# One Trainium2 core, a hybrid decoder layer in f32: the recurrence in chunks of 64 tokens instead of 32

## The chip, the cores and the metric

The kernel runs as one program on one core of a Trainium2 chip. The metric is device time in microseconds (us) from launch to end; lower is better. Engines are named as the profile names them: PE is TensorE's matmuls and PEld its weight loads, DVE is VectorE, ACT is ScalarE, POOL is GpSimd, SP is SyncE, which here only issues DMAs. Each engine works through its own queue in order and the engines meet at semaphores.

## The reference

One decoder layer over 2048 tokens of width 1024, all in f32. Half of the token mixer is an RWKV-7 recurrence with 8 heads of 64:

```python
def step(state, inp):                      # state: (v, k) per head
    sa = einsum('bhvk,bhk->bhv', state, a_t)
    state = state * w_t + sa[..., None] * b_t + v_t[..., None] * k_t
    y_t = einsum('bhvk,bhk->bhv', state, r_t)
    ...
y = (y - mean) * rsqrt(var + GN_EPS) * ln_x_w + ln_x_b       # over the 64 of a head
out = (y + bonus) * g
```

Around it stand an input projection (1024 to 2304 columns) with token shift, decay, gates and a normalised key, a second half of causal pooling, an output projection, norms, and a gated feed-forward layer of width 2816 with a short convolution.

## The kernel before

The program has three stages. **Project** (`phase_project`, four blocks of 512 tokens) computes the projection as triples of f32r products (L133 to L135), the elementwise work, and the operands a, b, k, r of the recurrence, each scaled by the cumulated decay. It stores them feature-major to DRAM, one scratch tensor each, in runs of 512 tokens (2 KB), and v and a also token-major (`vT`, `aT`; for `aT` PE turns 16 blocks of 128x128 per block of tokens, L899, and ACT copies them out of PSUM, L595). It also forms the products b.a inside chunks of 32 tokens (`ab`), from which DVE begins to solve the inverses of unit triangular 32x32 matrices for the first two blocks.

**Recur** (`phase_recur`) is the part that the change is about. It walks 16 tiles of 128 tokens (`iterations`), software-pipelined over the index i: tile i passes through the recurrence, tile i+1 is prepared, tile i+2 is loaded and its products of b and k with a and r (`grams`) are made, tile i-1 gets its outputs, tile i-2 its group norm, tile i-3 its scale, bonus and gate. A tile has CH = 4 chunks of C = 32 tokens, and heads stand in four pairs, so a unit is a chunk of a pair. Per unit the preparation forms z = X(am v) and w = X a (`z0_products`, `z`, `w_products`), where X is the 32x32 inverse. The recurrence itself is then, four times per tile, one after another:

- `from_state` (L1673): u = z + w S in PSUM, four products with K = 128 rows, since the two heads of a pair are laid block-diagonally;
- `read_u` (ACT, L1402): u to SBUF;
- `to_state` (L1681): S += b u + k v, eight products;
- `advance` (DVE, L1553, L1556, L1559): adds to the state and, after every second chunk, multiplies by the decay.

Between these links PE has other groups in its queue: transposes of b and k (`bk_transposes`, L1706), outputs (`from_r` L1694, `from_uv` L1702), the turn of a finished y (L1781), `z0_products` (L1729), `w_products` (L1747), `grams` (L1717) and `z` (L1666). POOL copies b and k into a zeroed operand of twice the size (L1353), and SP issues 18 DMAs an iteration. DVE still has to solve the inverses of the last two blocks of tokens; it does so in slices between its other work (`gap`, L1509 and L1511).

What sets the order is the code alone: the body of an iteration lists the groups engine by engine, and a group that reads another engine's result starts with a semaphore wait. Two PSUM banks (6 and 7) are used in turn for whatever is copied out by ACT.

**Mix and feed-forward** (from about 838 us on) starts its first output products in the last three iterations of the recurrence. It is not touched.

How the chip takes one product can be seen in `from_state`:

```python
for j in range(PAIRS):
    last = nc.tensor.matmul(ubank[p][urows(c4 % 2), c4 // 2, j, :], w[p][:, j, c4, :], st[p][c4][:, j, :],
                            start=False, stop=True, skip_group_check=True)
```

Four products are written, and the profile shows eight matmuls and eight weight loads: an f32 product is two passes. (A transpose is one pass.) Which part of the array a product uses follows from partitions: the rows are the partitions of its operands, the columns the partitions of its result in PSUM. `w[:, j, c4, :]` takes all 128 rows and 64 columns.

## Time and profile before

| | |
|---|---|
| three runs | 2324.08, 2328.8, 2337.22 us; median 2328.8 us |
| profiled execution | span 2329.1 us (its own time is shown only as this span) |
| PE, PEld busy | 96%, 78% |
| DVE, ACT, POOL busy | 75%, 49%, 44% |
| mean granted TensorE clock | 0.987 of full speed |
| input projection and its elementwise work | 0 to about 548 us |
| recurrence, sixteen iterations | 568.4 to 832.1 us |

The page says for each engine how long it was busy. Busy time of PE is an upper bound, as the ends of matmuls are modelled and overlap: what a group of matmuls costs is read from the distance between its start and the start of the next group. "Idle before" says how long an engine stood before an instruction, and what ended that; "issue" is idle time for which the profile shows no cause. [...]

### The profile page before, as it was taken

How to read it: one execution, taken by the hardware profiler on the slowest of the kernel's cores; microseconds unless marked ns; L12 is line 12 of the kernel's file. 1: busy time of each engine (PE TensorE's matmuls, PEld its weight loads, DVE VectorE, ACT ScalarE, POOL GpSimd, SP SyncE). 2: the span in 40 equal slices, each digit the busy share in tenths (PEclk: the TensorE clock that was granted, in tenths of full speed). 3: DMA queues.
4: the chain of work that ended last, by engine and by line, in shares of the span. 5: the costliest groups of instructions: out<-in, count | busy, mean ns of one | idle time of the engine just before them, and what ended most of it. 6: DMA issues, size and time to landing. Idle time of an engine off the chain costs nothing.

```text
span 2329.1 us, 43634 instructions
## 1 busy us (share of the span) xinstructions
PE 2231.0 (96%) x16652; PEld 1816.6 (78%) x16652; DVE 1756.5 (75%) x1910; ACT 1141.8 (49%) x1795; POOL 1025.4 (44%) x726
## 2 busy tenths in 40 slices
PE   7999999996999979998999999999999999999998
PEld 6777777775878768887888888788788888887886
DVE  3756798994884466769989999666799898976565
ACT  5646556452445554444444444454554444444543
POOL 4636466571234335535776766100146555541000
PEclk9999999998999989999999999999999999999999
DMA  7364556347567547895434343677733332326774
GB/s 203 93 227 134 178 160 209 106 140 216 154 166 194 144 144 234 268 279 166 153 119 147 121 146 128 217 252 255 237 119 115 104 111 93 113 95 202 247 260 145
DMA packets 435819, 395.61 MB, mean 170 GB/s; under 512 B 59548, under 2 KB 352076, under 8 KB 432332
## 3 DMA queue, kind: packets, MB, share of 16 engines
q1 hardware_dynamic: 407804, 343.06, 47.8%
q10 hardware_dynamic: 27856, 50.34, 6.0%
q8 instruction: 111, 1.82, 0.3%
q14 instruction: 48, 0.39, 0.1%
HBM read 266.97 MB, written 126.35 MB: 169 GB/s over the span
## 4 chain that ended last, share of the span: by engine, by line
PE 55%; DVE 3%; DMA 2%; ACT 1%; issue 1%; SPq 0%; ACTq 0%; POOLq 0%; POOL 0%; DVEq 0%
PE late_bank L133 18%; PE late_bank L134 18%; PE late_bank L135 18%; DVE wt_lo L2906 1%; DMA scratch_a<-p_keep 1%; ACT wt_hi L2727 1%; PE late_bank L2199 1%; DMA o_lo<-scratch_q 0%; DVE wt_lo L2860 0%; DMA p_keep<-in_w_down 0%; DMA raw<-in_w_down 0%; DMA scratch_x<-x_tile 0%; DMA p_keep<-scratch_td 0%; DVE p_ub L2869 0%; DVE x_tile L2168 0%
## 5 line engine op out<-in xcount | busy, mean ns | idle before, releaser
L133 PE MATMUL late_bank<-o_hi,wt_hi 128*128 128x512 f32 x1232 | 481.3, 391 | 8.0 <-DVE o_lo L2962 3.3
L134 PE MATMUL late_bank<-o_lo,wt_hi 128*128 128x512 f32 x1232 | 480.7, 390 | 0.0
L135 PE MATMUL late_bank<-o_hi,wt_lo 128*128 128x512 f32 x1232 | 480.6, 390 | 0.0
L431 POOL TENSOR_TENSOR p_w_lo<-p_w_raw,p_w_hi 128x1024 fp32r<-128x1024 f32 x72 | 190.4, 2645 | 221.2 <-ACT p_w_hi L502 221.2
L133 PEld LDWEIGHTS late_bank<-o_hi,wt_hi 128*128 128x128 f32 x1232 | 232.0, 188 | 58.7 <-issue 7.2
L135 PEld LDWEIGHTS late_bank<-o_hi,wt_lo 128*128 128x128 f32 x1232 | 232.1, 188 | 48.8
L134 PEld LDWEIGHTS late_bank<-o_lo,wt_hi 128*128 128x128 f32 x1232 | 232.0, 188 | 47.8
L2597 POOL TENSOR_TENSOR tsum<-raw 128x512 f32<-128x512 f32 x43 | 106.2, 2469 | 358.5 <-DVE p_ub L2947 179.4
L133 PE MATMUL p_ppr<-p_hT_hi,p_w_hi 128*128 128x512 f32 x576 | 233.4, 405 | 0.2 <-ACT p_ring L513 0.2
L133 PE MATMUL late_bank<-wt_hi 128*128 128x512 f32 x572 | 223.2, 390 | 7.2 <-DVE wt_lo L2906 6.6
L135 PE MATMUL p_ppr<-p_hT_hi,p_w_lo 128*128 128x512 f32 x576 | 226.6, 393 | 0.0
L134 PE MATMUL p_ppr<-p_hT_lo,p_w_hi 128*128 128x512 f32 x576 | 226.5, 393 | 0.0
L135 PE MATMUL late_bank<-wt_hi,wt_lo 128*128 128x512 f32 x572 | 222.6, 389 | 0.0
L134 PE MATMUL late_bank<-wt_lo,wt_hi 128*128 128x512 f32 x572 | 222.6, 389 | 0.0
L2674 ACT ACTIVATE wt_hi<-tsum 128x512 fp32r<-128x512 f32 x172 | 107.4, 627 | 169.3 <-PE late_bank L135 165.2
L2906 DVE TENSOR_TENSOR wt_lo<-raw,wt_hi 128x1024 fp32r<-128x1024 f32 x96 | 121.3, 1265 | 90.9 <-ACT wt_hi L2727 90.5
L2869 DVE TENSOR_TENSOR p_ub<-late_bank,p_ub 128x512 f32<-128x512 f32 x220 | 150.2, 683 | 34.6 <-PE late_bank L135 33.3
L2860 DVE TENSOR_TENSOR wt_lo<-raw,wt_hi 128x512 fp32r<-128x512 f32 x130 | 153.5, 1181 | 28.8 <-ACT wt_hi L2674 28.7
L2727 ACT ACTIVATE wt_hi<-raw 128x1024 fp32r<-128x1024 f32 x96 | 101.6, 1061 | 116.0 <-PE late_bank L135 96.9
L2860 DVE TENSOR_TENSOR wt_lo<-tsum,wt_hi 128x512 fp32r<-128x512 f32 x173 | 153.3, 887 | 1.8 <-ACT wt_hi L2674 0.6
L133 PEld LDWEIGHTS p_ppr<-p_hT_hi,p_w_hi 128*128 128x128 f32 x576 | 109.2, 190 | 36.3 <-issue 12.7
L133 PEld LDWEIGHTS late_bank<-wt_hi 128*128 128x128 f32 x572 | 107.4, 188 | 32.4 <-issue 6.4
(328 smaller groups left out, 4679.3 us busy)
## 6 DMA issues: line engine op xcount, KB each, us to landing
raw<-in_w_up SPq DMA_DIRECT2D x88, 512.0 KB, 5.1
p_w_raw<-in_w_in SPq DMA_DIRECT2D x72, 512.0 KB, 3.9
scratch_a<-p_keep SPq DMA_DIRECT2D x22, 1280.0 KB, 4.5
raw<-scratch_a SPq DMA_DIRECT2D x96, 256.0 KB, 3.0
raw<-scratch_td SPq DMA_DIRECT2D x52, 256.0 KB, 3.7
p_keep<-scratch_a SPq DMA_DIRECT2D x47, 256.0 KB, 2.9
scratch_a<-p_keep SPq DMA_DIRECT2D x44, 256.0 KB, 2.0
raw<-in_w_down SPq DMA_DIRECT2D x44, 256.0 KB, 4.1
```

Of the source, the lines that this page charges most:

```text
L133: nc.tensor.matmul(out, lhs_hi, rhs_hi, start=start, stop=False, skip_group_check=again)
L134: nc.tensor.matmul(out, lhs_hi, rhs_lo, start=False, stop=False, skip_group_check=again)
L135: return nc.tensor.matmul(out, lhs_lo, rhs_hi, start=False, stop=stop, skip_group_check=again)
L431: nc.gpsimd.tensor_tensor(w_lo[i][:, :, :], w_raw[i][:, :, :], w_hi[i][:, :, :].bitcast(F32), ALU.subtract).then_inc(s_wl, 1)
L2199: last = nc.tensor.transpose(bank[:, 4 + 2 * p + k // 4, (k % 4) * P:(k % 4 + 1) * P], hx[p][:, k * P:(k + 1) * P], ident[:, :])
L2597: nc.gpsimd.tensor_tensor(T1, B12, B11, ALU.subtract).then_inc(s_t, 1)
L2674: nc.scalar.activation(wt_hi[:, ph, :, :], weights(p, ph), ACT.Copy).then_inc(s_uh, 1)
L2727: nc.scalar.activation(dn_hi[r], dn_raw[r], ACT.Copy).then_inc(s_dh, 1)
L2860: nc.vector.tensor_tensor(wt_lo[:, ph, :, :], weights(p, ph), wt_hi[:, ph, :, :].bitcast(F32), ALU.subtract).then_inc(s_ul, 1)
L2869: nc.vector.tensor_tensor(dst, bank[:, b, :], src, ALU.add).then_inc(s_cd, 1)
L2906: nc.vector.tensor_tensor(dn_lo[r], dn_raw[r], dn_hi[r].bitcast(F32), ALU.subtract).then_inc(s_dl, 1)
```

## The change

The recurrence now goes in chunks of L = 64 tokens, two per tile, so there are two serial steps where there were four.

- u is no longer z + w S with a prepared w = X a. Instead p = am v + a S is gathered in PSUM (`z` writes am v, `from_state` adds a S), ACT copies p of all eight heads at once (`take_p`), PE multiplies by the 64x64 inverse (`inverse`), and ACT copies u of all eight heads at once (`take_u`). So `w_products`, `aT` and its turning in the project stage, and `z0` go.
- The 64x64 inverse is built from two 32x32 inverses and a corner: `corner` (l21 = b.a between the two halves), `corner_right` (m1 = l21 X1), `corner_left` (X2 m1). It needs a DVE transpose of the upper inverse (`x1u`), second copies of the 32x32 blocks (`xd`, eight more small DMAs a tile) and three more copies by ACT.
- b and k lie compact: for each chunk of 64 tokens, one half of a 128-column operand is b and the other k. The project stage stores them so, two DMAs each, in runs of 64 tokens (256 B); a, r, bonus and gate are stored in runs of 128 tokens (512 B). POOL's copies into the zeroed operand go, and so does the block-diagonal layout: `from_state` and all products of b, k, a, r now use 64 rows per head.
- `grams` are made in iteration i for tile i+1 (before: i+2), in two parts with three masks of 512 columns instead of two of 1024 by DVE.
- POOL takes two elementwise steps of the group norm from DVE. DVE's slices of the solution are spread over five iterations per block instead of four.
- SP issues 17 DMAs an iteration (18 before), 12 of them for the inverse blocks (4 before).

The core of the diff:

```diff
+L = 2 * C
+HEADS = 2 * PAIRS
...
 def store_rk(b):
-    for key, at, ready, done in (("rt", R0, s_rt, s_rst), ("kt", K0, s_kt, s_kst)):
-        sp.wait_ge(ready, ONE + b + 1)
-        sp.dma_start(scr[key][:, :, bass.ds(b * TB, TB)], um[:, at:at + PAIRS, :]).then_inc(done, 16)
+    sp.wait_ge(s_rt, ONE + b + 1)
+    sp.dma_start(kind("ar", b, 1), tokens(um[:, R0:R0 + PAIRS, :])).then_inc(s_rst, 16)
+    sp.wait_ge(s_kt, ONE + b + 1)
+    for c in range(2):
+        sp.dma_start(chunk_kind(b, c, 1 - c), chunks(um[:, K0:K0 + PAIRS, :], c)).then_inc(s_kst, 16)
...
 def small(b, pair):
-    if pair == 0 and b > 0:
-        pe.wait_ge(s_abr, ONE + b)
-        rows(dec, [pm[:, g, :] for g in range(TT)], s_atn)
...
+def from_state(c2):
+    pe.wait_ge(s_z, ONE + i * 2 + c2 + 1)
...
+    for j in range(PAIRS):
+        for h in range(2):
+            last = nc.tensor.matmul(pbank[urows(c2), h, j, :], ar[now][half(h), j, 0, c2 * L:c2 * L + L],
+                                    st[p][c2][half(h), j, :], start=False, stop=True, skip_group_check=True)
+    last.then_inc(s_as, 1)
+def inverse(c2):
+    pe.wait_ge(s_p, ONE + i * 2 + c2 + 1)
+    for h in range(2):
+        for j in range(PAIRS):
+            u = h * PAIRS + j
+            last = nc.tensor.matmul(ubank[urows(c2), h, j, :], xt[now][urows(c2), u, :], pz[urows(c2), u, :],
+                                    start=True, stop=True, skip_group_check=True)
+    last.then_inc(s_xp, 1)
+def to_state(c2):
+    pe.wait_ge(s_u, ONE + i * 2 + c2 + 1)
+    for h in range(2):
+        for j in range(PAIRS):
+            last = nc.tensor.matmul(bank[half(h), SB, j * H:(j + 1) * H], bkt[p][:, c2, j * P + h * H:j * P + h * H + H],
+                                    uv[now][:, c2, h * PAIRS + j, :], start=True, stop=True)
+    last.then_inc(s_s, 1)
+def z(c2):
...
+    for h in range(2):
+        for j in range(PAIRS):
+            last = nc.tensor.matmul(pbank[urows(c2), h, j, :], am[q][vrows(c2), h, j, :], uv[nxt][vrows(c2), c2, h * PAIRS + j, :],
+                                    start=j == 0, stop=True, skip_group_check=True)
...
+def corner_left(h):
...
+    for j in range(PAIRS):
+        for c2 in range(2):
+            at = (h * PAIRS + j) * C
+            last = nc.tensor.matmul(bank[quad(c2, 0), ROT[t], at:at + C], x1u[quad(c2, h), j, :], m1[quad(c2, h), j, :],
+                                    start=True, stop=True)
+def grams_r(c2, second, done):
+    for j in range(PAIRS):
+        for h in range(2):
+            last = nc.tensor.matmul(gbank(second)[:, h, j, :], kinds[half(h), j, c2, :],
+                                    ar[nxt][half(h), j, 1, c2 * L:c2 * L + L], start=True, stop=True)
...
+def take_p(c2):
+    act.wait_ge(s_as, ONE + i * 2 + c2 + 1)
+    nc.scalar.activation(pz[urows(c2), :, :].rearrange("s (h j) v -> s h j v", h=2), pbank[urows(c2)], ACT.Copy).then_inc(s_p, 1)
```

In these, `urows(c)` are partitions 64c to 64c+63, `vrows(c)` the other half, `half(h)` the half of head h, and `quad(c, h)` 32 partitions.

PE's queue in the middle of an iteration before, from the second chunk's `from_state` to the third chunk's `to_state` (st01 is the state before the second chunk, uv and bkt the operands of `to_state`, p2_ark1 those of `from_uv`; the count of a row is of products, of which f32 ones are two passes):

```order
L1673 MATMUL late_bank<-p2_st01,w0 64x64 x4
L1706 MATMUL late_bank<-p2_ident,bk1 128x128 x4
L1681 MATMUL late_bank<-p2_uv2,bkt0 64x64 x8
L1702 MATMUL late_bank<-p2_uv1,p2_ark1 32x64 x32
L1706 MATMUL late_bank<-p2_ident,bk1 128x128 x4
L1673 MATMUL late_bank<-p2_st02,w0 64x64 x4
L1706 MATMUL late_bank<-p2_ident,bk1 128x128 x4
L1681 MATMUL late_bank<-p2_uv2,bkt0 64x64 x8
```

And now, the middle of an iteration from `corner` of the next tile over the first chunk's `to_state` to the second chunk's `inverse` (L1639 `corner`, L1618 `to_state`, L1670 and L1677 the grams, L1634 transposes, L1601 `from_state`, L1701 `from_uv`, L1645 `corner_right`, L1610 `inverse`):

```order
L1639 MATMUL late_bank<-bk1,ar1 32x32 x16
L1618 MATMUL late_bank<-p2_uv0,bkt0 64x64 x8
L1670 MATMUL late_bank<-ar1,bk1 64x64 x16
L1677 MATMUL late_bank<-ar1,bk1 128x64 x8
L1634 MATMUL late_bank<-p2_ident,bk1 128x128 x4
L1601 MATMUL late_bank<-p2_st01,first_ar 64x64 x8
L1701 MATMUL late_bank<-p2_uv3,p2_ark0 64x64 x16
L1645 MATMUL late_bank<-xd1,l21 32x32 x16
L1610 MATMUL late_bank<-p2_pz,xt0 64x64 x8
```

Between two links of the recurrence stood one short group before; now there are up to three longer ones, and a link is twice as many products.

On DVE, the stretch from the first to the second state update of an iteration during the solution, before (L1553 and L1556 with L1559 the updates, L1565 a mask, L1509 and L1511 a slice of the solution):

```order
L1553 TENSOR_TENSOR p2_st01<-late_bank,p2_st00 128x256
L1565 TENSOR_TENSOR p2_ark1<-late_bank,p2_causal 128x1024
L1509 TENSOR_TENSOR p2_prod<-p2_inv 128x30
L1511 TENSOR_TENSOR p2_inv<-p2_inv,p2_prod 128x30
L1556 TENSOR_TENSOR p2_sumst<-late_bank,p2_st01 128x256
L1559 TENSOR_TENSOR p2_st02<-p2_sumst,chunk_decay 128x256
```

And now (L1493 with L1495 the update, L1538 a sum for the norm, L1499 masks, L1458 and L1460 the solution):

```order
L1493 TENSOR_TENSOR p2_sumst<-late_bank,p2_st10 128x256
L1495 TENSOR_TENSOR p2_st11<-p2_sumst,chunk_decay 128x256
L1538 TENSOR_REDUCE p2_stat1<-p2_squares 128x8
L1499 TENSOR_TENSOR am0<-late_bank,p2_strict 128x512
L1499 TENSOR_TENSOR p2_ark0<-late_bank,p2_causal 128x512
L1458 TENSOR_TENSOR prod<-solve 128x84
L1460 TENSOR_TENSOR solve<-solve,prod 128x28x3
L1548 RECIPROCAL p2_stat1<-p2_stat1 128x8
L1458 TENSOR_TENSOR prod<-solve 128x108
L1460 TENSOR_TENSOR solve<-solve,prod 128x27x4
L1493 TENSOR_TENSOR p2_sumst<-late_bank,p2_st11 128x256
```

The masks of the next tile and two slices of the solution now stand between the two updates, and three slices ahead of the first.

## Rows read from the trace of the kernel before

**Rows 1.** Windows: length, busy of PE, PEld, DVE, ACT, POOL, clock, DMA share, GB/s.
```profile
568.37:832.13 263.76, 240.82 (x6568) 207.59 (x6565) 172.97 (x335) 132.05 (x300) 84.06 (x138) 0.98 0.59 160
617.04:632.46 15.42, 15.39 (x440) 13.35 (x436) 12.24 (x27) 8.60 (x20) 2.56 (x2) 1.00 0.44 128
```

**Rows 2.** Timeline of PE, one iteration: start, length, line, operands, passes.
```profile
617.04 0.68 PE L1673 MATMUL late_bank<-p_st,p_w 128*64 128x64 f32 x8
617.65 0.66 PE L1706 MATMUL late_bank<-p_ident,first_bk 128*128 128x128 f32 x4
618.24 0.69 PE L1681 MATMUL late_bank<-p_uv,p_bkt 128*64 128x64 f32 x16
618.85 0.65 PE L1694 MATMUL late_bank<-p_st,p_ar 64*32 64x64 f32 x32
619.43 0.66 PE L1781 MATMUL late_bank<-p_ident,p_y 128*128 128x128 f32 x4
...
621.83 1.10 PE L1702 MATMUL late_bank<-p_uv,p_ark 128*32 128x64 f32 x64
622.86 0.66 PE L1706 MATMUL late_bank<-p_ident,first_bk 128*128 128x128 f32 x4
...
628.77 1.13 PE L1747 MATMUL late_bank<-xt,atm 32*64 32x32 f32 x64
629.84 1.62 PE L1717 MATMUL late_bank<-ar,bk 128*64 128x64 f32 x48
631.38 1.15 PE L1666 MATMUL late_bank<-p_z,xt 64*64 64x64 f32 x32
```

**Rows 3.** Timeline of PE, where two groups in different columns meet.
```profile
627.01 0.50 PE L1673 MATMUL late_bank<-p_st,p_w 128*64 128x64 f32 x5
627.30 0.27 PE L1717 MATMUL late_bank<-ar,bk 128*64 128x64 f32 x1
627.35 0.22 PE L1673 MATMUL late_bank<-p_st,p_w 128*64 128x64 f32 x1
```

**Rows 4.** Weight loads by line: count, busy us, mean ns of one, idle before.
```profile
L1702 PEld LDWEIGHTS late_bank<-p_uv,p_ark 128*32 128x32 f32 x960 | 14.1, 110 | 2.0 <-issue 1.0
L1747 PEld LDWEIGHTS late_bank<-xt,p_atm 32*64 32x64 f32 x512 | 8.4, 133 | 0.6
L133 PEld LDWEIGHTS late_bank<-o_hi,wt_hi 128*128 128x128 f32 x1232 | 232.0, 188 | 58.7 <-issue 7.2
```

**Rows 5.** Waits of PE in the sixteen iterations: total us, times, longest.
```profile
PE late_bank L1673 <- DVE p_st L1553: 7.2, 4, 3.7
PE late_bank L1706 <- ACT p_mo L1446: 5.1, 5, 1.6
PE late_bank L1681 <- ACT p_uv L1402: 3.4, 5, 1.5
```

**Rows 6.** Groups by line in the sixteen iterations, columns as in rows 4.
```profile
L1509 DVE TENSOR_TENSOR p_prod<-p_inv 128x30 f32<-128x30 f32 (+14 forms) x60 | 23.7, 396 | 0.9
L1556 DVE TENSOR_TENSOR p_sumst<-late_bank,p_st 128x256 f32<-128x256 f32 x32 | 13.6, 425 | 39.0 <-PE late_bank L1681 38.7
L1392 ACT ACTIVATE p_bkt<-late_bank 128x512 f32<-128x512 f32 x32 | 18.8, 590 | 2.5 <-PE late_bank L1706 2.5
L1369 POOL TENSOR_TENSOR p_mo<-p_mo,p_gate 128x512 f32<-128x512 f32 x13 | 18.5, 1426 | 1.0
```

**Rows 7.** Timeline of PE in the project stage, the turning of a and what follows.
```profile
159.94 1.91 PE L899 MATMUL p_pm<-p_ident,p_dec 128*128 128x128 f32 x16
161.60 0.48 PE L133 MATMUL p_ppr<-p_hT_hi,p_w_hi 128*128 128x512 f32 x1
```

**Rows 8.** Timeline, start of the recurrence: PE and SP's queue.
```profile
557.18 1.11 PE L1706 MATMUL late_bank<-p_ident,first_bk 128*128 128x128 f32 x4 [4.01 <-DMA p_lnb<-in_ln_x_b]
559.00 1.91 SPq L1222 DMA_DIRECT2D xt<-scratch_inv  x4
```

**Rows 9.** Timeline of PE, the last y's turn, after the recurrence.
```profile
848.86 0.66 PE L1781 MATMUL late_bank<-p_ident,p_y 128*128 128x128 f32 x4 [1.94 <-DVE p_y L1627]
```

More of the change, by code:

```diff
@@ L77, in constants @@
     p = np.arange(P)[:, None]
-    t = np.arange(C)[None, :]
-    s = p % C
     parts = {
@@ L652, in _ @@
                             high_w(n + WB)
-                        if f == 1 and b > 0:
-                            a_rows(b - 1, [pm[:, g, :] for g in range(TT)])
                         if f == 2:
@@ L1670, in from_state @@
-                    def from_state(c4):
-                        pe.wait_ge(s_sn, ONE + i * CH + c4)
-                        for j in range(PAIRS):
-                            last = nc.tensor.matmul(ubank[p][urows(c4 % 2), c4 // 2, j, :], w[p][:, j, c4, :], st[p][c4][:, j, :],
-                                                    start=False, stop=True, skip_group_check=True)
-                        last.then_inc(s_p1, 1)
-                    def to_state(c4):
-                        pe.wait_ge(s_u, ONE + i * CH + c4 + 1)
-                        for j in range(PAIRS):
-                            for h2 in range(2):
-                                last = nc.tensor.matmul(bank[half(h2), SB, j * H:(j + 1) * H], bkt[p][:, j * CH + c4, half(h2)], now[:, c4, j, :],
-                                                        start=True, stop=True)
-                        last.then_inc(s_s, 1)
@@ new lines, in transposed, with corner @@
+                    def transposed(c2):
+                        return lambda o, j: nc.tensor.transpose(o[:, j * P:(j + 1) * P], kinds[:, j, c2, :], ident[:, :])
+                    def corner(o, u):
+                        h, c2, j = u % 2, u // 2 % 2, u // 4
+                        return nc.tensor.matmul(o[quad(c2, h), j * C:(j + 1) * C], ar[nxt][half(h), j, 0, c2 * L + C:c2 * L + L],
+                                                kinds[half(h), j, c2, c2 * L:c2 * L + C], start=True, stop=True)
@@ new lines, in grams_first @@
+                    def grams_first():
+                        pe.wait_ge(s_gm, ONE + 3 * (i + 1))
+                        for j in range(PAIRS):
+                            for c2 in range(2):
+                                for h in range(2):
+                                    last = nc.tensor.matmul(gbank(False)[vrows(c2), h, j, :], kinds[half(h), j, c2, (1 - c2) * L:(2 - c2) * L],
+                                                            ar[nxt][half(h), j, 0, c2 * L:c2 * L + L], start=True, stop=True)
+                        grams_r(0, True, s_ga)
@@ L1791, in body @@
                     if a2:
-                        bk_transposes(2)
+                        wait_read(pe, i, "l21")
+                        turn("m1", corner_right, 2 * HEADS)
                     if b:
-                        from_state(2)
-                    if a2:
-                        bk_transposes(3)
-                    if b:
-                        to_state(2)
+                        inverse(1)
                     if o:
@@ L1801, in body @@
                     if a2:
-                        z0_products()
+                        corner_left(0)
                     if b:
-                        from_state(3)
-                    if a1:
-                        grams(0)
-                    if b:
-                        to_state(3)
-                    if a2:
-                        w_products()
-                    if a1:
-                        for j in range(1, PAIRS):
-                            grams(j)
-                    if a2:
-                        wait_read(pe, i, "z0")
-                        z()
+                        to_state(1)
+                    if a2:
+                        corner_left(1)
+                        grams_second()
+                        if b:
+                            pe.wait_ge(s_u, ONE + i * 2 + 2)
+                        z(0)
+                        z(1)
                     if i == N:
```

734 lines of the change are left out of this document (325 added, 409 removed).

## The prediction

> **What bounds the kernel now.** The page comes first: in the table above PE is busy for 96% of the span, and every other engine is well below. The windows come next [rows 1]: the sixteen iterations take 263.76 us, 16.5 each, and PE is busy for 240.8 of them at a mean clock of 0.98. In a quiet iteration (617.04 to 632.46) PE is busy for 15.39 of 15.42 us. The timeline of that iteration [rows 2] shows group behind group without a hole: the serial recurrence hides completely behind the preparation of the next tile, and the iteration is as long as its matmuls. The waits [rows 5] explain most of the 23 us in which PE stood: 7.2 for DVE's state (3.7 of it once, in the first iteration, where DVE waits to begin the solution), 5.1 for the slot of `mo`, 3.4 for u; some 7 us remain without such a cause, 0.4 an iteration. So the question is whether the new iteration has fewer microseconds of matmuls. That there are two links instead of four matters only if PE then stands.
>
> **What a pass costs.** Rows 2 hold the price. `from_uv` is 64 passes over four column quarters in 1.03 us (621.83 to 622.86), `from_r` 32 such passes in 0.58. The difference, 32 passes or 8 per quarter, is 0.45: 57 ns for a pass of 64 moving columns in its part of the columns, and 0.13 for a group's start. This fits the others: `z`, 16 passes in each column half, 1.08 (59 ns each); the 48 of L1717, 24 per half, 1.54; `from_state` 8 in one half, 0.61; `to_state` 16 in two halves, also 0.61; a group of four transposes 0.59, 115 ns each. So time on PE is passes per column part times 57 ns, plus about 0.14 a group. Groups in different columns run into each other for some three passes [rows 3], 0.17 us. What the trace doesn't show is two products of 64 rows each in the same columns, one in the upper and one in the lower rows. `w_products` comes nearest: K = 32, four row groups, two column halves, 64 passes in 1.07, 15 ns a pass, so 29 ns per column half. By the loads of each shape a weight load grows from 110 to 133 to 188 ns for 32, 64 and 128 columns [rows 4], 0.8 ns a column, some 53 ns for 64. A column half in which loads of 53 ns come every 29 has two at once, in different rows. I take from this that row halves overlap; the other reading, that a load is hidden and 29 ns is just half of 57 because only 32 columns move, is the rival that costs.
>
> **The change on PE, an iteration.** Passes and price, with row halves overlapping: `from_state` 2x16 at 28.5 ns, 0.91 (before 4x8 at 57: 1.82). `inverse` 2x16, all in one quadrant, at 57: 1.82, new. `to_state` 2x16, heads now outer, so eight passes in one half and then eight in the other, at 57: 1.82 (the same product count as a tile had in 4x16 at 28.5). `z` 2x16 in one quadrant each: 1.82 (`z` and `z0` before: 64 at 28.5, also 1.82). First grams 32 in four quadrants: 0.46. The grams with r, 2x16 passes with 128 weight columns: as dear as a transposing pass, 115, halved by the row halves: 1.82. `from_uv` 32 at 28.5: 0.91; `from_r` the same: 0.91. Twelve transposes (twenty before): 1.38. `corner` and `corner_right` 2x32 of 32 columns at 14.7: 0.94; `corner_left` 32 at about 14.7: 0.47. Sum 13.3. Nineteen groups begin with a wait or a change of shape, at 0.14: 2.7. Three seams overlap, 0.17 each: -0.5. Together 15.4 us, against 15.4 before. The change takes away `w_products`, half the `from_state` passes' price and eight transposes, and it spends the same on `inverse`, the corner and orders that leave a column half empty. The number of passes hardly moves: 440 in rows 1, 428 now.
>
> **What PE waits for.** I walk an iteration from `from_state(0)` at 0, with 0.03 us from PE to ACT and 0.1 from ACT to PE as the timeline has it, and 0.6 for a copy of 512 columns [rows 6] (a copy's price goes by columns, not partitions). p is copied at 0.7 to 1.3, behind it t0 to 1.9; PE turns t0 and y until 1.8, `inverse(0)` to 2.9, `from_r`, `corner` to 4.0; u is copied by 3.6, so `to_state(0)` runs without a wait to 5.1. DVE adds and scales (0.43 each [rows 6]) by 6.1; `from_state(1)` comes only at 7.1. Then the first holes: `corner_right` needs bank 7, which ACT frees after p(1) and t1 at 9.1, 0.3 late; `corner_left` needs m1, which ACT copies behind u(1), 0.4 late. The second update is done by 14.3, the grams, `z` and `z` last to 16. So 0.6 of waits, the 0.7 less 0.1 where I rounded up. DVE was busy for 12.2 us in the iteration of rows 1, which is one of the solution; it loses two updates, half a mask, two norm steps and two of eight slices, gains a transpose and stays under 16. A slice is about 1 us (60 instructions of L1509 in 23.7 us [rows 6], as many of its partner L1511, in 54 slices), and three stand ahead of the first update: DVE is through by about 4.0, the update may start at 5.2. ACT has 132.05 / 16 = 8.3 us an iteration and gets no more: four copies of p and u, two of b and k and five small ones for four of u, four of b and k, z and four of w. POOL gives up eight copies and takes two elementwise steps of 1.4 us [rows 6]. SP issues 17 DMAs at about 0.5 us (1.91 for four [rows 8]), 8.5 us. The wait for the slot of `mo` goes (two buffers); those for u and the state are now the 0.6.
>
> An iteration is then 15.4 + 0.6 + 0.4 without a cause = 16.4, against 16.5: the sixteen are about 1.4 us shorter in all (263.8 - 16 x 16.4). The unknown is PE's 15.4: if seams cost nothing extra it is 14.3, if the corner groups and `corner_left` go at 28.5 it is 16.8. That is -18 to +21 us over 15 iterations.
>
> **Outside the loop.** In the project stage PE no longer turns a: 16 transposes in 1.66 us [rows 7], in three blocks; and 1.75 by the same rate after the last: -6.7. PE is busy throughout there, so this is taken in full; nothing lies beside it that could hide it. The stores of b and k now go in 256 B runs, the others in 512 B runs instead of 2 KB: up to 8 us more DMA time a block, of which I let nothing reach PE; between 0 and +6. [...]
>
> Start of the recurrence: PE first waits for the last parameter [rows 8]; in SP's queue these now stand behind 12 inverse and 2 v loads, 7 us, where 4 loads stood behind them. Against this POOL's building of the first operand goes, and the preparation is one iteration shorter by its grams. I take +1.5, between -3 and +5. The first iteration's wait for the solution's inputs stays.
>
> End: the last y now passes through POOL twice, in whose queue a part of `w_lo` and two steps of `mo` of 1.4 us [rows 6] stand; PE waits 1.94 for the last y already [rows 9]. I take +3, between 0 and +6.
>
> Sum: 2329.1 - 1.4 - 6.7 + 1.5 + 3 = 2325.5, say 2325. The profiled span is 0.3 us above the median of the three runs, so no shift is made.
>
> **Rivals.** *Row halves take turns* (slower). If two products in the same columns and different rows follow each other, `from_state` costs 0.91 more, the first grams 0.46, the grams with r up to 1.85 (nothing if their weight load hides): 1.4 to 3.2 an iteration. At 2.3, less 0.3 of holes that they fill, it is 2.0 x 15 = +30: 2355. For it: 29 ns in `w_products` is exactly half of 57. Against it: the load times [rows 4]. It decides from 1 us an iteration on. [...]
>
> *PE queues further ahead than three passes* (faster). Then the two heads' halves of `to_state` and the two of `z` overlap as if interleaved: -0.9 and -0.9, of which waits take back 0.5: -1.3 x 15 = -20: 2305. For it: in rows 3 the younger group starts with older passes pending. Against: it starts only after five of eight.
>
> *DVE's slices make the state late.* In the eight full iterations of the solution the first update slips by 1 us over its slack: +8, 2333. For it: the one real wait of PE now is for this state [rows 5]. Against: 1 us of slack in the walk.
>
> **How the numbers follow.** Forecast 0.45, row halves in turn 0.25, queueing ahead 0.22, late state 0.08. A measurement tells 0.5%, about 12 us, from no change. The forecast's own range is 2305 to 2345; a third of it lies below 2317, an eighth above 2341. Faster: 0.15 + 0.19 + 0.01 = 0.35. Slower: 0.05 + 0.21 + 0.03 = 0.29. Same 0.36. With both neighbours, 2295 to 2358.
>
> **What would show it.** In the windows of the changed kernel, PE busy in nearly the whole of an iteration of 16 to 17 us. `from_state`, 16 passes, about 0.6 us to the next group: right; 1.05: the first rival. `inverse` about 1.05 and `to_state` 1.0; `to_state` at 0.6 is the second. Waits before `corner_right` and `corner_left` of a few tenths. `L899` with 64 passes fewer. I am wrong in kind if PE stands for more than 2 us an iteration, or if the clock of the loop falls well below 0.98: then latency, not matmuls, is the bound.

## The result: 58 us slower, and the profile after

The changed kernel takes 2387.5 us (median of four runs, 2383.0 to 2400.9) against 2329.5 (2324.1 to 2337.2): a ratio of 1.026, 95% interval 1.022 to 1.030. Forecast were 2325, range 2295 to 2358. Its profiled execution took 2400.9 with a span of 2399.1; it is 13 us above the median, so what follows explains 70 us of span, of which the median shows 58.

The windows of the changed kernel: project stage; first DMA of the recurrence to the first `from_state`; the sixteen iterations; an iteration at full clock; one that was at half clock for two thirds; the end; the rest. Columns as in [rows 1].

```profile
0.00:576.37 576.37, 511.41 (x3168) 385.18 (x3168) 396.85 (x400) 290.92 (x440) 291.17 (x193) 0.95 0.54 151
576.37:602.17 25.80, 12.20 (x197) 10.71 (x197) 4.03 (x8) 2.50 (x6) 1.41 (x4) 0.50 0.54 140
602.17:894.63 292.46, 270.00 (x5558) 246.11 (x5557) 149.64 (x309) 116.17 (x256) 64.56 (x54) 0.82 0.49 139
773.20:788.73 15.53, 14.64 (x368) 13.39 (x366) 9.72 (x23) 7.31 (x17) 4.69 (x4) 1.00 0.77 221
806.93:828.24 21.31, 20.75 (x367) 18.88 (x366) 5.14 (x11) 7.33 (x17) 3.87 (x4) 0.66 0.43 124
894.63:934.64 40.01, 31.26 (x169) 24.83 (x169) 17.70 (x17) 15.80 (x31) 20.22 (x12) 0.84 0.43 132
934.64:2399.10 1464.46, 1437.63 (x6348) 1186.79 (x6348) 1159.49 (x1143) 689.28 (x1000) 619.45 (x368) 0.99 0.53 172
```

The same stretches of the kernel before; its iterations are in [rows 1].

```profile
0.00:549.14 549.14, 513.89 (x3232) 391.13 (x3232) 393.71 (x402) 299.20 (x456) 301.39 (x202) 0.99 0.54 167
549.14:568.37 19.23, 13.92 (x272) 12.40 (x273) 5.99 (x7) 4.50 (x9) 5.59 (x11) 0.71 0.57 150
832.13:870.50 38.37, 28.73 (x236) 22.56 (x237) 24.98 (x26) 17.38 (x32) 15.52 (x8) 0.90 0.58 172
870.50:2329.10 1458.60, 1433.63 (x6348) 1182.90 (x6348) 1158.89 (x1143) 688.66 (x1000) 618.87 (x368) 0.99 0.53 173
```

Length against length: project stage +27.2, start of the recurrence +6.6, iterations +28.7 (292.46 against 263.76), end +1.6, rest +5.9. The bound between the first two is SP's first load for the recurrence; by the load of `ident`, which stood third among the constants before (at 553.66) and now stands first, they are +22.7 and +11.1. The rest is no effect of the change: the untouched stage took 1457 to 1465 us in the twelve experiments too. The clock of the iterations is 0.82 where it was 0.98, yet an iteration at full clock takes 15.53, hardly more than the 15.42 of [rows 1]. So the time is not in the matmuls. The rows that answer to [rows 2], one iteration of PE at full clock:

```profile
774.84 1.08 PE L1610 MATMUL late_bank<-p_pz,xt 64*64 64x64 f32 x15
775.82 0.63 PE L1693 MATMUL late_bank<-p_st,first_ar 64*64 64x64 f32 x15
776.38 0.46 PE L1639 MATMUL late_bank<-first_bk,ar 64*32 64x32 f32 x32
776.76 0.97 PE L1618 MATMUL late_bank<-uv,bkt 128*64 128x64 f32 x16
777.66 0.69 PE L1670 MATMUL late_bank<-ar,first_bk 64*64 64x64 f32 x32
778.28 1.11 PE L1677 MATMUL late_bank<-ar,first_bk 64*128 64x64 f32 x16
779.32 0.66 PE L1634 MATMUL late_bank<-p_ident,first_bk 128*128 128x128 f32 x4
779.91 0.68 PE L1601 MATMUL late_bank<-p_st,ar 64*64 64x64 f32 x16
780.52 1.15 PE L1701 MATMUL late_bank<-p_uv,ark 128*64 128x64 f32 x32
782.00 0.45 PE L1645 MATMUL late_bank<-xd,l 32*32 32x32 f32 x32 [0.32 <-ACT bkt L1362]
...
784.55 0.44 PE L1660 MATMUL late_bank<-p_m,x1u 32*32 32x32 f32 x16 [0.56 <-issue]
784.92 0.97 PE L1618 MATMUL late_bank<-uv,bkt 128*64 128x64 f32 x16
```

Start to start, `from_state` (L1601) takes 0.61, the first grams (L1670) 0.62, the grams with r (L1677) 1.04, `to_state` (L1618) 0.90, `inverse` (L1610) 0.9 to 1.0. Two waits stand in it: 0.32 before `corner_right` (L1645) for ACT's copy of the second transposes, and 0.56 before `corner_left` (L1660). The profile calls the second one "issue"; ACT's timeline has the copy of m1 at 784.17, right behind that of u, and `corner_left` starts 0.1 after its end. Iteration by iteration the lengths run 20.5, 20.8, 15.4, 18.9, 15.5, 23.2, 19.9, 19.6, 17.2, 15.5, 18.2, 21.3, 15.5, 16.5, 18.1: four of them at or near 15.5, one of 16.5 with a further wait of 0.9, the other ten with a stretch at half clock, two of these with a wait of 2.5 or 2.6 for DVE's state as well.

One such fall, in windows of 1 us: the first wait is in the first row, the second one in the second and third.

```profile
796.90:797.90 1.00, 0.68 (x44) 0.53 (x38) 0.10 (x1) 0.48 (x1) 0.00 (x0) 1.00 0.20 31
798.90:799.90 1.00, 0.62 (x19) 0.48 (x15) 0.00 (x0) 0.79 (x3) 0.00 (x0) 1.00 1.01 225
799.90:800.90 1.00, 0.82 (x24) 0.81 (x25) 0.20 (x1) 0.76 (x3) 0.42 (x1) 0.92 0.93 359
800.90:801.90 1.00, 1.00 (x17) 0.88 (x17) 0.00 (x0) 0.00 (x0) 0.63 (x1) 0.50 1.02 360
820.00:821.00 1.00, 1.00 (x22) 1.00 (x22) 0.00 (x0) 0.98 (x2) 0.00 (x0) 0.50 0.00 0
```

PE had stood for 0.88 us in all when the clock went from 1.00 to 0.50, and it stayed there for 20 us although PE was busy in every one of them. In all, the loop spends 108 us at half clock, 12 before. In the kernel before the three falls inside the loop come behind 2.0 to 3.7 us of standing (the longest is the first iteration's wait for the state in [rows 5]) and last 3.4 to 6.8 us.

A fall does not follow every time. Leaving out the first iteration, the changed kernel has both waits at full clock in ten iterations, and four of them are followed by a fall.

**The project stage.** ACT in the first block of the changed kernel, with the DMAs that its own queue issues:

```profile
128.83 0.41 ACTq L602 DMA_DIRECT2D scratch_vT<-p_gate  x1
129.28 0.67 ACTq L525 DMA_DIRECT2D scratch_bg<-p_tmp  x1
129.98 12.22 ACTq L683 DMA_DIRECT2D scratch_bk<-p_alpha  x2
142.25 0.21 ACT L520 ACTIVATE p_pin<-p_pin 128x16 f32<-128x16 f32 x1 [13.45 <-issue]
```

And in the kernel before:

```profile
130.56 1.42 ACTq L523 DMA_DIRECT2D scratch_bt<-p_alpha  x1
132.02 0.22 ACT L518 ACTIVATE p_pin<-p_pin 128x16 f32<-128x16 f32 x1 [2.57 <-issue]
```

The same megabyte of b: 1.42 us in ACT's queue in runs of 2 KB, 12.22 in runs of 256 B. A DMA's issue is an instruction of ACT, and nothing else happens there while it lasts; the `hT` copies for the next block come 12 us late, then DVE's, then PE. PE's waits in the project stage, after:

```profile
PE p_ptr L968 <- DVE p_hT_lo L705: 35.9, 4, 12.0
PE p_pm L918 <- ACT p_pin L522: 5.9, 1, 5.9
```

and before:

```profile
PE p_ptr L979 <- DVE p_hT_lo L712: 5.9, 4, 1.7
```

That is 36 us more of waiting in these two. Other waits make 4 to 5 us more, those at L915, which only the kernel before has, make 8.5 less, and 6.7 us of transposes are saved [rows 7]: 25 to 26 us. PE's last work of the stage ends at 571.57 instead of 541.59, 30.0 later; the 4 to 5 us that are left lie in the work itself, whose clock is 0.95 instead of 0.99 over the stage, and were not taken apart.

**The start.** PE waits for `lnb` as in [rows 8], but SP issues it later, at 9.2 us after its first DMA for the recurrence (before 5.5):

```profile
585.61 0.51 SPq L1249 DMA_DIRECT2D p_lnb<-in_ln_x_b  x1
587.93 1.12 PE L1634 MATMUL late_bank<-p_ident,first_bk 128*128 128x128 f32 x4 [16.35 <-DMA p_lnb<-in_ln_x_b]
```

PE begins 11.6 us after that first DMA (before 8.0, at 557.18), and what it prepares then runs wholly at half clock, in 14.2 us (before 11.2, of which 6.6 at half clock).

### The profile page after: what moved, and what is told of

It reads as the page before. It is cut to its first block, busy times and chain, and to the rows that moved or that the text cites. A ratio compares the mean times of both kernels' runs of the same rounds, so it can differ in the third digit from the quotient of the medians.

```text
span 2399.1 us, 40954 instructions
## 1 busy us (share of the span) xinstructions
PE 2262.5 (94%) x15436; PEld 1853.6 (77%) x15436; DVE 1727.7 (72%) x1875; ACT 1114.7 (46%) x1731; POOL 996.8 (42%) x629
## 4 chain that ended last, share of the span: by engine, by line
PE 54%; DMA 3%; DVE 2%; ACT 1%; issue 1%; SPq 1%; POOL 0%; ACTq 0%; POOLq 0%; DVEq 0%
PE late_bank L133 18%; PE late_bank L135 18%; PE late_bank L134 18%; DMA raw<-in_w_up 1%; DMA scratch_a<-p_keep 1%; DVE wt_lo L2855 1%; ACT wt_hi L2676 1%; PE late_bank L2148 0%; DMA raw<-in_w_down 0%; DMA p_keep<-in_w_down 0%; DMA p_keep<-scratch_td 0%; DVE x_tile L2117 0%; SPq L1932 0%; DMA scratch_x<-x_tile 0%; DVE p_ub L2896 0%
## 5 line engine op out<-in xcount | busy, mean ns | idle before, releaser
L133 PEld LDWEIGHTS p_ppr<-p_hT_hi,p_w_hi 128*128 128x128 f32 x576 | 109.2, 190 | 40.2 <-issue 16.8
```

What stands on the lines that cost most here:

```text
L133: nc.tensor.matmul(out, lhs_hi, rhs_hi, start=start, stop=False, skip_group_check=again)
```

## Experiments

Two theories on the project stage and two on the loop were open. For the stage: ACT is held by the issue of its stores, or *traffic* (short runs slow the DMA engines for everybody). For the loop: *short waits take the clock* (0.9 us of standing an iteration is enough), or *a thin array* (nearly all products now use 64 rows and 64 columns or less, and the waits have no part in it).

**SP stores b.**

```diff
-act.wait_ge(s_bt, ONE + b + 1)
-for c in range(2):
-    act.dma_start(chunk_kind(b, c, c), chunks(alpha[:, :, :], c)).then_inc(s_btst, 16)
 def store_rk(b):
     ...
+    sp.wait_ge(s_bt, ONE + b + 1)
+    for c in range(2):
+        sp.dma_start(chunk_kind(b, c, c), chunks(alpha[:, :, :], c)).then_inc(s_btst, 16)
```

> The changed kernel with the two stores of b per block issued by SP (behind those of k) instead of by ACT; same runs of 256 B, same bytes. Theory 'ACT is held': while ACT's queue pushes the 256 B runs out (12 to 13 us per block in the changed kernel) it copies nothing, PE waits for the operands of the next block. Then ACT's idle before L520 (59 us over four blocks) falls under 10, PE's waits at L968 fall from 36 to about 6 us, the project stage ends 20 to 27 us earlier (576.3 to about 552) and the kernel takes about 2363 us. Rival 'traffic': the short runs slow the DMA engines for everybody, whoever issues them; then the waits move to SP's weight loads and the time stays between 2380 and 2390 us.

Measured: 2367.9 us (2364.5 to 2375.3), 19.6 less than the changed kernel; ratio to before 1.017 (1.013 to 1.020). SP's first load for the recurrence comes at 551.81 instead of 576.37. SP is now the one that is held, and PE's wait is down to 10.5 us:

```profile
130.35 11.26 SPq L347 DMA_DIRECT2D scratch_bk<-p_alpha  x2
```

```profile
PE p_ptr L968 <- DVE p_hT_lo L705: 10.5, 4, 4.1
```

The store costs its issuer nearly as much (10.9 to 12.9 us a block). SP can bear it: up to 560 us it still stands for 239.5 us in 42 waits at L336, before its weight loads, for POOL to free their slots (314.2 in 55 in the changed kernel), and ACT's waits for these loads are 19.6 us in eight instead of 21.3 in eight; "traffic" is refuted: the same runs and bytes, and PE's wait at L968 is 25 us shorter. It stays 5 us above that of the kernel before.

**The kernel before with short runs.** The converse, with nothing else of the change in it:

```diff
-store("bt", alpha[:, :, :], b, s_btst)
+for c in range(2):
+    act.dma_start(scr["bt"][:, :, bass.ds(b * TB, TB)].rearrange("p j (g c t) -> p j g c t", c=2, t=2 * C)[:, :, :, c, :],
+                  alpha[:, :, :].rearrange("p j (g c t) -> p j g c t", c=2, t=2 * C)[:, :, :, c, :]).then_inc(s_btst, 16)
```

The waits for `s_btst` count two DMAs a block accordingly.

> The kernel before with one thing changed: ACT stores b in two DMAs of every second piece of 64 tokens, so in runs of 256 B instead of 2 KB; same bytes, same place in ACT's queue, same scratch layout, k untouched. Theory 'ACT is held': ACT's queue takes 8 to 12 us a block for b where it took 1.4, PE waits 4 to 7 us more at each block boundary, in all +15 to +24 us: about 2350 us. Rival 'not b alone': only together with the other short stores (k, a, r) does it reach PE; then 2330 to 2335 us.

Measured: 2348.0 us (2341.9 to 2350.8) against 2331.3 on the same chip, ratio 1.0065 (1.0045 to 1.0085). ACT's queue and PE's wait:

```profile
130.90 8.64 ACTq L690 DMA_DIRECT2D scratch_bt<-p_alpha  x2
```

```profile
PE p_ptr L981 <- DVE p_hT_lo L714: 26.7, 4, 9.2
```

SP's first load for the recurrence moved from 549.14 to 565.93, +16.8, the same as the whole kernel (+16.6). The run length of one tensor's store, on the queue of an engine that has other work, is worth 17 us here. In the changed kernel, where SP stores k in such runs just ahead of it, b takes 12.2 instead of 8.6 us in this block.

**Links first.**

```diff
-if a2:
-    wait_read(pe, i, "l21")
-    turn("m1", corner_right, 2 * HEADS)
 if b:
     inverse(1)
+if a2:
+    wait_read(pe, i, "l21")
+    turn("m1", corner_right, 2 * HEADS)
 ...
-if a2:
-    corner_left(0)
 if b:
     to_state(1)
 if a2:
+    corner_left(0)
     corner_left(1)
```

> The changed kernel with two swaps in PE's order of an iteration: inverse(1) ahead of corner_right, and to_state(1) ahead of corner_left(0); the same instructions. Each swap should give ACT the time for the copy that PE waits for (0.31 and 0.57 us an iteration). Theory 'short waits take the clock': the TensorE clock of the loop falls to half because PE stands for these 0.9 us in every iteration; then the loop's mean clock rises from 0.81 to above 0.93, and its 295 us come down to 255 to 265: about 2355 us. Rival 'a thin array': the clock falls because nearly every group uses half or a quarter of the array; then the clock stays at 0.78 to 0.85 and only the waits themselves are gained, 13 us at most: 2374 to 2385 us.

Measured: 2366.2 us, but from 2353.5 to 2386.8 in four runs (ratio 1.018, 1.012 to 1.024). The profiled one is the fastest of the four. In it the two waits are gone, and so are the falls behind them; the sixteen iterations:

```profile
602.24:850.99 248.75, 234.02 (x5555) 212.02 (x5555) 148.19 (x306) 115.79 (x256) 64.37 (x54) 0.96 0.57 162
```

A quiet iteration is 14.79 us, and 18 us of the loop are at half clock instead of 108. Behind the start there are three falls: two with waits of 2.5 and 3.5 us for DVE's state, one behind 1.2 us before the grams with r, for which the profile shows no cause. So far "short waits" holds, in this kernel. The runs spread over 33 us, though, and the median gained 21 us where 32 were expected: the clock of the slower three has no trace.

**Waits made in the kernel before**, first two an iteration, then four:

```diff
-bk_transposes(1)
 to_state(1)
+bk_transposes(1)
```

The same swap at `to_state(2)`, and in the second kernel at `to_state(0)` and (with `grams(0)`) at `to_state(3)` too.

> The kernel before with two swaps in PE's order: to_state(1) ahead of the transposes behind from_state(1), and to_state(2) ahead of those before it, so that PE has to wait for ACT's copy of u twice an iteration, about 0.5 us each; the same instructions. Theory 'short waits take the clock': the clock of the recurrence falls from 0.98 to below 0.9, and the loop is 30 to 50 us longer (16 from the waits, the rest from the clock): 2360 to 2380 us. Rival 'a thin array' or a clock that has nothing to do with the waits: clock 0.97 to 0.98, and +12 to +16 us: 2341 to 2346 us.

> The kernel before with a wait of about 0.5 us made at all four links of an iteration (to_state directly behind from_state, four swaps), so PE stands for about 2 us in 17.5. Theory 'standing alone takes the clock, the two waits were too few': the clock of the loop falls below 0.93 and the time is above 2375 us. Rival 'the array must be thin as well, as beside the corner products': clock 0.96 to 0.99, +2 us an iteration and no more: 2350 to 2362 us.

Measured: 2340.1 (ratio 1.003, 1.001 to 1.005) and 2342.7 us (1.005, 1.003 to 1.008). With four, PE waits 64 times for u and the clock does not care:

```profile
562.38:842.40 280.02, 240.54 (x6567) 206.00 (x6564) 172.56 (x334) 133.69 (x299) 85.59 (x138) 0.98 0.55 149
```

```profile
PE late_bank L1681 <- ACT p_uv L1402: 30.9, 64, 1.2
```

39 us of standing in 280, nearly twice as much as in the changed kernel (22 in 292), and no fall behind these waits alone; the one fall in this loop, at 566.6, comes with a wait of 1.6 us for DVE's state. "Short waits take the clock" is false as a rule by itself. The second kernel's time is 7 us below even the rival's range (2350 to 2362): an iteration is 1.0 us longer, not 2, and in its profiled execution the recurrence's first load came at 542.7 instead of 549.1, though the stage is the same in both. What differs from the changed kernel is what PE does around the waits.

**Dense work elsewhere, dense work beside the waits.** Two kernels on the changed one, both waits left as they are:

```diff
 if b:
+    for n in range(8):
+        nc.tensor.transpose(bank[:, SB, PAIRS * H + n % 2 * P:PAIRS * H + n % 2 * P + P], ident[:, :], ident[:, :])
     inverse(0)
```

```diff
-turn("l21", corner, 2 * HEADS)
+turn("l21", blank, PAIRS)
 ...
-turn("m1", corner_right, 2 * HEADS)
+turn("m1", blank, PAIRS)
 ...
+def blank(o, j):
+    return nc.tensor.transpose(o[:, j * P:(j + 1) * P], zero[:, :], ident[:, :])
```

and in each `corner_left` two of these for its 16 passes.

> The changed kernel, with eight more passes of 128 x 128 (transposes of a constant into an unused part of a PSUM bank) ahead of inverse(0) in every iteration: 0.92 us of work more, 6 us away from the two waits, which stay as they are. Theory 'standing beside thin work takes the clock, dense work protects it': the falls become fewer or shorter, the loop's clock rises from 0.81 to above 0.88, and the time is equal or less in spite of 15 us more work: 2370 to 2390 us. Rival 'only the waits count': clock 0.78 to 0.84 and the time goes up by the work, to 2400 us or more.

> The changed kernel, with the three groups of corner products (96 passes of 32 rows by 32 columns) replaced by twelve transposes of 128 x 128 of a zero tile into the same banks, with the same semaphores; the corner of the inverses is left out of the computation (it is zero). A group takes 0.5 to 0.6 us instead of 0.4 to 0.75, so the waits before corner_right and corner_left stay within 0.2 us of what they were. Theory 'thin work beside the waits': the falls behind waits of 0.9 us vanish, the loop's clock rises to 0.92 or more, the loop takes 250 to 265 us instead of 287 to 294, total near 2355 us. Rival 'only the waits count': clock near 0.82, total 2380 to 2392 us.

Measured: 2411.2 us with the eight passes ahead of `inverse(0)`, 24 more than the changed kernel. The loop's clock is 0.85. Of 14 iterations with both waits at full clock seven are followed by a fall, with nothing but these 0.9 us (once 1.2) in the 6 us before. So dense work at another place of the iteration does not protect. With the corner groups replaced: 2374.3 us (2370.2 to 2379.4), 13 less, though an iteration now has 0.3 us more work; this kernel leaves the corner of the inverses out. The waits are the same to a hundredth:

```profile
822.20 0.63 PE L1652 MATMUL late_bank<-p_ident,p_zero 128*128 128x128 f32 x4 [0.33 <-ACT bkt L1365]
824.93 0.41 PE L1652 MATMUL late_bank<-p_ident,p_zero 128*128 128x128 f32 x2 [0.56 <-issue]
```

```profile
603.42:874.09 270.67, 248.51 (x4314) 218.21 (x4314) 147.51 (x306) 116.27 (x257) 63.74 (x55) 0.92 0.53 149
```

From 701 us on, ten iterations (nine of 15.87 us, one of 16.98) pass without a fall, each with both waits; the only fall between 635 us and the end of the loop, at 676.7, comes 5 us behind a wait of 2.3 us for DVE's state. The rest of the half clock is at the start, until 635.7. One trace each, but the counts are far apart. Iterations with both waits at full clock, without the first and without this one behind 2.3 us, and the falls behind the waits:

| kernel | iterations | falls |
|---|---|---|
| changed | 10 | 4 |
| SP stores b | 10 | 3 |
| eight passes ahead of `inverse(0)` | 14 | 7 |
| corner groups replaced | 13 | 0 |

So in this kernel the falls took both: the two waits (without them, in "links first", they are gone), and the corner groups next to them. What it is in these groups is open: they were replaced by 12 transposes of a zero tile for 96 products of 32 rows by 32 columns, so size, number, kind and content of the passes changed together, and no run separates them.

**Three edits together**, SP stores b, links first, and a third: in SP's queue `lnw` and `lnb` go ahead of `spread(0)`, with a wait for the inverse blocks before the first `corner_right`.

> The changed kernel with three edits together: SP stores b (the first experiment), the two links first in PE's order (the third), and in SP's queue the two group-norm parameters ahead of the loads of the inverse blocks at the start of the recurrence (with a wait for those blocks ahead of the first corner_right). Theory 'three independent losses': the gains add up: project stage about 24 us earlier, loop near 250 to 270 us, and the first iteration starts about 5 us sooner after the stage's end (20 instead of 25.5 us): 2320 to 2338 us, equal to the kernel before. Rival 'they hide one another': the clock falls elsewhere and the total stays above 2345 us.

Measured: 2334.8 us (2327.8 to 2346.6), ratio 1.002 (1.000 to 1.004): the three losses are 52.7 of the 58 us. The first two edits gave 19.6 and 21.3 alone, which leaves 11.8 for the third and for what they do together; the third did not run by itself. From the first DMA to the first `from_state` it takes 18.45 us, 7.4 less, still at half clock throughout. The iterations take 260.3 us at a clock of 0.91.

**Alternating orders** on top of these (z over the chunks, `to_state` over the heads, the latter shown):

```diff
-for h in range(2):
-    for j in range(PAIRS):
+for j in range(PAIRS):
+    for h in range(2):
```

> The same three edits, and the products of z and of to_state in an order that alternates: z over the two chunks (different rows and columns of the array), to_state over the two heads (different columns). Theory 'orders that leave a part of the array empty cost their full time': z takes 0.9 us instead of 1.7, each to_state 0.6 instead of 0.9, so 1.4 us an iteration less on PE; the links have slack for most of it: a quiet iteration 13.4 to 13.9 us instead of 14.8, about 15 us less than the kernel with the three edits. Rival 'latency is next': PE then stands for p, u and the state, the clock falls more often, and nothing or less than 5 us is gained.

Measured: 2340.8 us (2327.1 to 2349.3), ratio 1.003 (1.001 to 1.006): nothing gained. `to_state` did go from 0.90 to 0.62 and z from about 1.6 to 1.15, a quiet iteration from 14.79 to 14.12:

```profile
759.24 1.15 PE L1628 MATMUL late_bank<-p_uv,am 64*64 64x64 f32 x32
760.64 0.68 PE L1600 MATMUL late_bank<-p_st,p_ar 64*64 64x64 f32 x16 [0.25 <-PE late_bank L1628]
```

But PE's waits for the state rose from 6.1 to 12.7 us and the loop's clock fell from 0.91 to 0.87. The rival expected was the right one.

**DVE's slices.** First the third slice moved behind the first update, then the slices of each block also begun two places later, so that the first one, too, stands behind the update:

```diff
-gap(2)
 ...
 if b:
     advance(0)
+gap(2)
```

```diff
-part = GAPS * (i % TURNS) + n
-if kb >= BLOCKS or part >= PARTS:
+part = GAPS * (i % TURNS) + n - 2
+if kb >= BLOCKS or not 0 <= part < PARTS:
```

> The three edits of the fifth experiment, and DVE's third slice of the solution moved from ahead of the first state update to behind it. Theory 'DVE's slices make the state late': the waits of PE for p_st (8.3 us in four times in the third experiment) fall to 3 or less, the falls of the clock behind them go too, 5 to 12 us less than without. Rival 'the slices only move': the masks then come late, and PE waits for them instead; no difference beyond 3 us.

> The kernel of the eighth run (three edits and DVE's third slice behind the first update), and the slices of a block begin two places later, so that the first one, which waits for its load, stands behind the first state update of its iteration and not ahead of it. Theory 'DVE waits for the load ahead of the update': PE's waits for p_st fall from 4.0 to under 2 us, the long fall of the clock behind them goes: 2320 to 2330 us against 2334. Rival: the wait moves to the masks behind it, 2331 to 2337 us.

Measured: 2334.4 us for the first, no difference. Its trace shows why; DVE, and PE's wait of 2.3 us for the state:

```profile
658.61 1.23 DVE L1448 TENSOR_TENSOR solve<-solve,above 128x1024 f32<-128x1024 f32 x1 [5.49 <-DMA solve<-scratch_ab]
```

```profile
662.78 0.68 PE L1600 MATMUL late_bank<-p_st,ar 64*64 64x64 f32 x16 [2.28 <-DVE p_st L1494]
```

The first slice of a block waits for its load, and the update stands behind it in DVE's queue; then the clock falls for 27 us. With the slices begun behind the update: 2316.8 us (2309.6 to 2322.2), ratio 0.994 (0.992 to 0.996), faster than the kernel before. The wait for the state is down to 1.1 us, once. That is 18 us less than the run before, more than the 4 to 14 expected: in the trace the fall of 27 us is gone, and the half clock of the start ends at 576.4 instead of 598.7.

**A warm start** on top of that:

```diff
 if i == -1:
+    for n in range(24):
+        nc.tensor.matmul(bank[:, SB, PAIRS * H + n % 2 * P:PAIRS * H + n % 2 * P + P], scr["first_bk"][:, 0, 0, :],
+                         scr["first_bk"][:, 1, 0, :], start=True, stop=True)
     pe.wait_ge(s_par, ONE + 80)
```

> The kernel of the tenth run, with 24 products of 128 x 128 columns (operands already in place, result unused) at the head of PE's queue in the recurrence, in the time in which it waits for its first parameter. Theory 'the loop starts at half clock since PE stood before it': the first iterations run at the full clock about 20 us sooner, 8 to 14 us less than the tenth run: 2310 to 2322 us, and less than the kernel before. Rival 'the first iteration's own waits bring the half clock anyway': no difference beyond 3 us.

Measured: 2313.4 us (2309.9 to 2317.2), ratio 0.994 (0.992 to 0.996). The 3.4 us to the run before are within the spread of both, so the expected 8 to 14 are not shown; the rival ("no difference beyond 3 us") is nearer. The clock does rise at 558.0, but it falls again at 568.2, behind 2.0 us of waits in the first tile's preparation, for 10.2 us. The two rows are its start and its iterations:

```profile
552.70:570.98 18.28, 16.23 (x245) 15.28 (x247) 2.95 (x6) 2.50 (x6) 1.40 (x4) 0.78 0.46 106
570.98:810.10 239.12, 230.91 (x5574) 208.84 (x5574) 157.20 (x310) 116.74 (x257) 63.62 (x55) 0.98 0.62 177
```

The start is at 0.78 of the clock instead of 0.50 without the warm start, and the sixteen iterations take 24.6 us less than those of [rows 1] (this window even ends a group later, at the last `from_uv`).

## Why the prediction was wrong

It put the sum at -4 us and the range at -34 to +29; the medians differ by +58.

- **The stores: the step that failed first.** "I let nothing reach PE; between 0 and +6." I priced DMA time of the engines that move the bytes, and that without a row: none of [rows 1] to [rows 9] holds a store, and no run shows the "8 us more DMA time a block" or the bound of +6. The time in which ACT issues a store was not in the sum at all. Measured: ACT held for 11 to 13 us a block, PE 30 us more behind it; PE's last work of the stage 30.0 us later in place of 6.7 earlier (+0 to +6). The tensor b alone makes 17 (second experiment) to 20 us (first). Short runs do cost DMA time: between 125 and 150 us ACT's queue moved the same 4.19 MB in 8784 packets instead of 2112, and they took 61.1% of the DMA engines' time instead of 47.6%. But the price came through the issuing queue.
- **The clock: the term that failed most.** An iteration was "15.4 + 0.6 + 0.4", all of it at the clock of [rows 1], so -1.4 us for the sixteen; they took 28.7 more. I had taken 0.6 us of waits as a cost of 0.6 us. They were 0.88, and in the profiled run four falls stand behind nothing else. At full clock an iteration is 15.53, 0.9 less than forecast, and sixteen of them are 248 us: the other 44 us go with the half clock and the waits for the state. One sentence was right as a warning: "I am wrong in kind if PE stands for more than 2 us an iteration, or if the clock of the loop falls well below 0.98". It fell to 0.82. But what it went on to say, that latency would then be the bound, is not what the runs show: PE stood for 22 us, 1.4 an iteration, and the rest is work done at half clock. Standing alone does not settle it either: in the kernel before with four waits an iteration, 39 us of it left the clock at 0.98.
- **The start of the recurrence.** "+1.5, between -3 and +5", measured +6.6. Counted from SP's first DMA, `lnb` is issued 3.8 us later than before, and PE starts 3.5 later, less than the 7 that I counted. What I took off against it, a preparation "one iteration shorter by its grams", did not come: the first tile's preparation is 14.2 us long instead of 11.2 and runs at half clock from end to end, which I had left out. With two small loads moved, the stretch is 7.4 shorter.
- **The iteration's matmuls: right, and a little dear.** 15.4 forecast, 14.64 busy at full clock. `from_state` at 0.61, the first grams at 0.62 and the grams with r at 1.04 are what overlapping row halves give, so *row halves take turns* (0.25) is refuted. The "428" passes of the text are a slip: its own groups sum to 364, the trace has 368, and the 15.4 does not use the number. Groups in one quadrant or one column half cost 0.90 instead of the 1.05 that 57 ns and 0.14 a start make; with `inverse` and `to_state` twice each that is 0.6, nearly all of the 0.8. ACT's copies cost what the walk took: 0.59 us for 64 partitions by 512 columns (p) and 0.60 for 128 by 512 (b and k), 0.37 for 32 by 256; in the kernel before 0.38 for 64 by 256.
- ***PE queues further ahead*** is refuted too: `to_state` took 0.90, and 0.62 only when written in alternation.
- ***DVE's slices make the state late*** had 0.08 and a price of +8. It was real, and dearer than that: waits of 2.5 and 2.6 us, each with a fall of the clock. Before the first, the slices ahead of the update took 6.0 us, not 3: three of their eight instructions took 1.2 to 1.3 us where the others took 0.4, each of the three beside a step of POOL; before the second, DVE had stood for 3.9 us until the slice's load came, which the prediction did not have. Moving the slices was worth 18 us on the mended kernel (2334.4 to 2316.8).
- **The end.** +3 forecast, +1.6 measured; the last y waits 2.94 for POOL where it waited 1.94 for DVE [rows 9].

The rival that came true was not among mine: no case had a clock other than 0.98. In the median the losses are: stores 20, start and the two waits with their clock 33 (2367.9 to 2334.8), 5 left over. Chunks of 64 tokens were not the cause by themselves: with the issuer of b, the order in PE's and DVE's queues and SP's first loads mended, the kernel is 0.6% faster than the one before, a small gain that is clear of the scatter, with the sixteen iterations 239 to 245 us instead of 264.

## What to carry to other kernels

A DMA issued from a computing engine costs that engine the whole time of its issue (ACT 12.22 us for b in 256 B runs, 1.42 in 2 KB runs); when a layout change cuts the runs, look at the issuer's queue first, and give the store to a queue that has time to spare (SP here). Where PE is busy nearly all the time, waits of 0.9 us between small products can be followed by 10 to 20 us at half clock (in 4 of 10 iterations here; in the kernel before with four waits each, in none of 16 behind them alone). By an estimate from the iteration of 21.31 us, which had 14.3 us at half clock and was 5.8 longer than a quiet one, that is 4 to 8 us of lost time each: order the queue so that the links of a serial chain stand ahead of the fillers, and price the walk at either clock. Work that waits for a load does not belong ahead of the link in an in-order queue (DVE stood 5.49 us for one, and PE 2.28 behind it).

## What I had not expected of the hardware

- Stores of b in 256 B runs held ACT 10.7 to 13.2 us a block in the changed kernel, and 8.6 to 10.6 in the kernel before, where k's went in long runs; in 2 KB runs 1.4. The same stores held SP for 10.9 to 12.9. Two DMAs of k in 256 B runs, issued by SP shortly before ACT's stores, took 3.9 in all. Of two equal DMAs the first can be short: in the kernel before with short runs it took 1.4 us in every block, the second 7.2 to 9.1. So the issue time is not a fixed price per run; what else sets it no run shows.
- The clock fell from 1.00 to 0.50 behind 0.88 us of standing (two waits, among passes of 32 by 32) in 4 of 10 iterations, and stayed there for 10 to 20 us in which PE was busy nearly throughout; with transposes of 128 by 128 in the same places and the same waits it did not fall in any of 13; in the kernel before, it took 2.0 to 3.7 us of standing and came back in 3.4 to 6.8.
- The same kernel's runs then spread: 2353.5 to 2386.8 us in four runs for one order of the queue, where the kernel before spread over 19 us in 31 runs (2322.1 to 2340.9).
